# Narrow projections with high and low weights side by side, and a later-keys product in two split passes

## What was changed

In both narrow projections the high and low weights of a contraction tile stand side by side as one stationary operand, and two matmuls take the place of three; the product of the two low parts is thereby computed too. The two halves of the result, now on different partitions, are added later: by the gates' second product, whose weights are loaded twice, and by a float32 matmul with two stacked identities, which takes the place of a transpose. The sums over later keys take fp32r operands: ScalarE writes the high part of the terms, VectorE the low part, and TensorE makes two passes of two matmuls where there were three float32 ones.

```diff
-        narrow_hi = sb("narrow_hi", [P, KT * ROPE], F32R)
-        narrow_lo = sb("narrow_lo", [P, KT * ROPE], F32R)
+        narrow = sb("narrow", [P, KT * 2 * ROPE], F32R)
+        narrow_hi, narrow_lo = narrow[:, 0:KT * ROPE], narrow[:, KT * ROPE:]
...
+        tri_r, one_r = narrow_hi[:, 768:896], narrow_hi[:, 896:1024]
+        s_hi, s_lo = ([w[:, 384 * i:384 * i + 384] for i in range(2)] for w in (narrow_hi, narrow_lo))
...
-            sp.dma_start(g_alpha, gla_alpha_up[0]).then_inc(alpha_landed, 16)
+            for r in range(2):
+                sp.dma_start(g_alpha[GR * r:GR * r + GR, :], gla_alpha_up[0]).then_inc(alpha_landed, 16)
...
# ScalarE, two_heads
-                for s in (4, 5, 6):
+                for s in (4, 5):
                     piece(b, s)
+                for par in range(2):
+                    act.wait_ge(ssel_ready, i * 2 + (par + 1))
+                    a.activation(s_hi[par], sp_[par], ACT.Copy).then_inc(shi_ready, 1)
+                piece(b, 6)
                 for par in range(2):
                     act.wait_ge(sarg_done, i * 2 + (par + 1))
                     a.activation(sa[par], ps[:, 6 + par, 0:384], ACT.Exp).then_inc(sw_ready, 1)
...
# VectorE, two_heads
-                ahead(i * 2 + (B_MIX + 1))
+
+                def keys_rest():
+                    for par in range(2):
+                        dve.wait_ge(shi_ready, i * 2 + (par + 1))
+                        v.tensor_tensor(s_lo[par], sp_[par], s_hi[par].bitcast(F32), ALU.subtract).then_inc(slo_ready, 1)
+
+                ahead(i * 2 + (B_MIX + 1), between={2: [keys_rest]})
...
# TensorE
-            def narrow(out_, hi, lo, n, ks):
+            def both_parts(out_, n, ks):
 
                 for k in ks:
-                    w = slice(n * k, n * k + n)
-                    m.matmul(out_, hi[:, w], a_hi[:, k, :], start=k == 0, stop=False)
-                    m.matmul(out_, lo[:, w], a_hi[:, k, :], start=False, stop=False)
-                    ins = m.matmul(out_, hi[:, w], a_lo[:, k, :], start=False, stop=k == KT - 1)
+                    w = narrow[:, 2 * n * k:2 * n * k + 2 * n]
+                    m.matmul(out_, w, a_hi[:, k, :], start=k == 0, stop=False)
+                    ins = m.matmul(out_, w, a_lo[:, k, :], start=False, stop=k == KT - 1)
                 return ins
...
-                        pe.wait_ge(ssel_ready, i * 2 + (par + 1))
-                        z, s = ps[:, 6 + par, :], sp_[par]
-                        m.matmul(z[:, 0:256], neg_tri[:, :], s[:, 0:256], start=False, stop=False, skip_group_check=True)
-                        m.matmul(z[:, P:256], neg_one[:, :], s[:, 256:384], start=False, stop=False, skip_group_check=True)
-                        m.matmul(z[:, 256:384], neg_tri[:, :], s[:, 256:384], start=False, stop=True,
-                                 skip_group_check=True).then_inc(sarg_done, 1)
+                        pe.wait_ge(slo_ready, i * 2 + (par + 1))
+                        z = ps[:, 6 + par, :]
+                        for s in (s_hi[par], s_lo[par]):
+                            m.matmul(z[:, P:256], one_r, s[:, 256:384], start=False, stop=False, skip_group_check=True)
+                            ins = m.matmul(z[:, 0:384], tri_r, s, start=False, stop=s is s_lo[par], skip_group_check=True)
+                        ins.then_inc(sarg_done, 1)
...
                     for t in range(T):
-                        ins = m.transpose(ps[:, 7, 256 + ROPE * t:256 + ROPE * t + ROPE], kr_t[:, P * t:P * t + P], ident[0:ROPE, 0:ROPE])
+                        ins = m.matmul(ps[:, 7, 256 + ROPE * t:256 + ROPE * t + ROPE], kr_t[:, P * t:P * t + P], ident_two[:, :],
+                                       start=True, stop=True)
                     ins.then_inc(kr_back, 1)
```

More of the change, by code:

```diff
@@ L143, in build @@
         kr_raw = even[:, 5120:6144]
-        kr_hi, kr_lo = narrow_hi[:, :], narrow_lo[:, :]
+        kr_two_parts = narrow[:, :].rearrange("p (k a n) -> p k a n", k=KT, a=2)
+        kr_hi, kr_lo = kr_two_parts[:, :, 0, :], kr_two_parts[:, :, 1, :]
         lat = even[:, 0:2048].rearrange("p (t n) -> p t n", t=T)
@@ L165, in build @@
         ga_raw = work[:, 3072:3072 + KT * GR]
-        ga_hi, ga_lo = narrow_hi[:, 0:KT * GR], narrow_lo[:, 0:KT * GR]
+        ga_two_parts = narrow[:, 0:KT * 2 * GR].rearrange("p (k a n) -> p k a n", k=KT, a=2)
+        ga_hi, ga_lo = ga_two_parts[:, :, 0, :], ga_two_parts[:, :, 1, :]
         g_b = work[:, 2048:3072]
@@ L171, in build @@
         g_bias = work[:, 4096:4608]
-        g_alpha = work[0:GR, 4608:5120]
+        g_alpha = work[0:2 * GR, 4608:5120]
         att_junk = work[:, 2048:2304]
         g_e2 = g_b
+        tri_r, one_r = narrow_hi[:, 768:896], narrow_hi[:, 896:1024]
+        s_hi, s_lo = ([w[:, 384 * i:384 * i + 384] for i in range(2)] for w in (narrow_hi, narrow_lo))
         sa = [work[:, 2048 + 768 * i:2432 + 768 * i] for i in range(2)]
@@ L180, in build @@
         rope_m2 = work[:, 3328:3584]
-        kr_t = work[0:ROPE, 3584:3840]
+        kr_t = work[:, 3584:3840]
         kr_tok = work[:, 3840:3968].rearrange("p (t n) -> p t n", t=T)
         ident = sb("ident", [P, P])
+        ident_two = sb("ident_two", [P, ROPE])
         tri16 = sb("tri16", [P, P])
@@ L202, in build @@
         rstd = sb("rstd", [P, 24])
-        ga_t = work[0:GR, 2048:2048 + T * P]
+        ga_t = work[0:2 * GR, 2048:2048 + T * P]
         idle = sb("idle", [P, 2])
@@ L228, in build @@
         sarg_done, sw_ready, swm_ready, sy_done, sy_ready = (sem(n) for n in ("sarg_done", "sw_ready", "swm_ready", "sy_done", "sy_ready"))
+        ones_ready, shi_ready, slo_ready = sem("ones_ready"), sem("shi_ready"), sem("slo_ready")
         ang_ready, trig_ready = sem("ang_ready"), sem("trig_ready")
@@ L485, in stream_sums @@
                 step(g.tensor_tensor(ssum[:, dst:dst + 2], v[:, :, 0], v[:, :, 1], ALU.add))
+            g.tensor_tensor(ident_two[:, :], ident[:, 0:ROPE], ident[:, ROPE:P], ALU.add).then_inc(consts, 1)
             pool.sem_inc(res_added, 2)
@@ L608, in _ @@
                     act.wait_ge(ga_landed, 16)
-                    a.activation(ga_hi, ga_raw, ACT.Copy).then_inc(ga_ready, 1)
+                    a.activation(ga_hi, ga_raw.rearrange("p (k n) -> p k n", k=KT), ACT.Copy).then_inc(ga_ready, 1)
                 if s == 2:
@@ L682, in two_heads @@
                 a.activation(gate, gate, ACT.Silu).then_inc(silu_ready, 1)
+            act.wait_ge(gat_done, 1)
+            act.wait_ge(consts, 10)
+            a.activation(tri_r, neg_tri[:, :], ACT.Copy).then_inc(ones_ready, 1)
+            a.activation(one_r, neg_one[:, :], ACT.Copy).then_inc(ones_ready, 1)
             two_heads(0, {1: [lambda: heads_out(C_MIX - 1)]})
@@ L729, in kr_weights @@
                 act.wait_ge(kr_landed, 16)
-                a.activation(kr_hi, kr_raw, ACT.Copy).then_inc(krw_ready, 1)
+                a.activation(kr_hi, kr_raw.rearrange("p (k n) -> p k n", k=KT), ACT.Copy).then_inc(krw_ready, 1)
             ahead(B_LAT + 1, between={4: [kr_weights]})
@@ L744, in kr_taken @@
                 act.wait_ge(kr_done, 1)
-                a.activation(kr_t, ps[0:ROPE, 7, 0:T * P], ACT.Copy).then_inc(kr_out, 1)
+                a.activation(kr_t, ps[:, 7, 0:T * P], ACT.Copy).then_inc(kr_out, 1)
             def kr_turned():
@@ L895, in _ @@
                     dve.wait_ge(ga_ready, 1)
-                    v.tensor_tensor(ga_lo, ga_raw, ga_hi.bitcast(F32), ALU.subtract).then_inc(ga_ready, 1)
+                    v.tensor_tensor(ga_lo, ga_raw.rearrange("p (k n) -> p k n", k=KT), ga_hi.bitcast(F32), ALU.subtract).then_inc(ga_ready, 1)
                 if s == 2:
@@ L939, in gates_taken @@
                 dve.wait_ge(gat_done, 1)
-                v.tensor_copy(ga_t, ps[0:GR, 6, 0:T * P]).then_inc(gat_ready, 1)
+                v.tensor_copy(ga_t, ps[0:2 * GR, 6, 0:T * P]).then_inc(gat_ready, 1)
             def gates_biased():
@@ L1044, in kr_weights @@
                 dve.wait_ge(krw_ready, 1)
-                v.tensor_tensor(kr_lo, kr_raw, kr_hi.bitcast(F32), ALU.subtract).then_inc(krw_ready, 1)
+                v.tensor_tensor(kr_lo, kr_raw.rearrange("p (k n) -> p k n", k=KT), kr_hi.bitcast(F32), ALU.subtract).then_inc(krw_ready, 1)
             ahead(B_LAT + 1, between={5: [kr_weights]})
@@ L1264, in gates_down @@
                 ks = range(PK * j, PK * j + PK)
-                return narrow(ps[0:GR, 6, 0:T * P], ga_hi, ga_lo, GR, ks)
+                return both_parts(ps[0:2 * GR, 6, 0:T * P], GR, ks)
             def first_chunk(j):
@@ L1289, in gates_up @@
                 pe.wait_ge(gat_ready, 1)
-                pe.wait_ge(alpha_landed, 16)
+                pe.wait_ge(alpha_landed, 32)
                 for t in range(T):
@@ L1354, in _ @@
                     heads_transposed(c - 1, 0, U_QK + c - 1)
-            pe.wait_ge(consts, 11)
+            pe.wait_ge(ones_ready, 2)
             def two_heads(i, before=None):
@@ L1479, in rotary_keys @@
```

(6 more changed lines are left out.)

## What the kernel has to compute

```python
def stick_breaking_attention(q, k, v):          # 8 heads of 128, layer 0
    ...
        z = jnp.einsum('bhqd,bhkd->bhqk', q_blk, kh).astype(jnp.float32) * scale
        mask = key_pos[None, :] < q_pos[:, None]
        log_stay = jnp.where(mask, jax.nn.log_sigmoid(-z), 0.0)
        later = lax.cumsum(log_stay, axis=3, reverse=True) - log_stay
        w = jnp.where(mask, jnp.exp(jax.nn.log_sigmoid(z) + later), 0.0)
    ...
def even_layer(x, norm_g, w_in, alpha_up, alpha_bias, gla_norm_g, w_out):
    h = rmsnorm(x, norm_g)
    z = h @ w_in
    ... # ga: 16 columns of z
    log_f = jax.nn.log_sigmoid((ga @ alpha_up + alpha_bias).astype(jnp.float32)) / GLA_GATE_NORM
    ...
def odd_layer(x, positions, norm_g, w_in, q_norm_g, w_q_up, kv_norm_g, w_kv_up, w_out):
    h = rmsnorm(x, norm_g)
    q_lat, kv_lat, k_rope, gate = jnp.split(h @ w_in, _split_points(ODD_SIZES), axis=-1)   # k_rope: 64 columns
    ...
    k_rope = apply_rope(k_rope, cos, sin)
```

## The kernel as it stood

| what | value |
|---|---|
| median of 3 runs | 827.33 us (827.25 to 827.43) |
| the profiled execution | 827.48 us, span 825.5 us |
| TensorE (PE) busy | 807.1 us, 98% of the span |
| VectorE (DVE) busy | 458.8 us, 56% |
| ScalarE (ACT) busy | 407.7 us, 49% |
| GpSimd (POOL) busy | 110.2 us, 13% |
| granted TensorE clock, mean | 0.998 |

### One profiled run, no edit

The page is one execution under the profiler, slowest core; times in us unless marked ns, Lnnn a source line. Parts: engine busy times, 40 slices in busy tenths (PEclk is TensorE's granted clock), DMA queues, the critical chain, the costliest instruction groups (busy, mean ns, idle before and its releaser), DMA issues.

```text
span 825.5 us, 11915 instructions
## 1 busy us (share of the span) xinstructions
PE 807.1 (98%) x4221; PEld 689.7 (84%) x4221; DVE 458.8 (56%) x650; ACT 407.7 (49%) x604; POOL 110.2 (13%) x200
## 2 busy tenths in 40 slices
PE   5999999999999999999999999999999999999996
PEld 4878888888888888887888888888899999988885
DVE  4565665655445454555545655354657776765554
ACT  4664344345445455545345554445456555544443
POOL 5400212210001000022000010041000000000222
PEclk9999999999999999999999999999999999999999
DMA  8855565656665666552557566566555345435522
GB/s 276 304 149 163 156 162 144 179 153 179 176 180 157 179 180 172 179 172 93 189 188 225 159 192 187 152 178 192 165 160 159 112 134 189 149 121 177 185 71 102
DMA packets 76939, 139.07 MB, mean 168 GB/s; under 512 B 8872, under 2 KB 13136, under 8 KB 76768
## 3 DMA queue, kind: packets, MB, share of 16 engines
q1 hardware_dynamic: 76320, 137.44, 55.9%
q10 hardware_dynamic: 576, 1.05, 0.4%
HBM read 136.37 MB, written 2.10 MB: 168 GB/s over the span
## 4 chain that ended last, share of the span: by engine, by line
PE 95%; DVE 2%; issue 1%; ACT 1%; DMA 0%; POOL 0%; POOLq 0%; DVEq 0%; ACTq 0%
PE ps L1202 24%; PE ps L1204 24%; PE ps L1203 24%; PE ps L1513 2%; PE ps L1512 2%; PE ps L1514 2%; PE ps L1223 2%; PE ps L1327 2%; PE ps L1595 1%; PE ps L1556 1%; PE ps L1555 1%; PE ps L1554 1%; PE ps L1566 1%; PE ps L1284 1%; DMA xs<-in_x 0%
## 5 line engine op out<-in xcount | busy, mean ns | idle before, releaser
L845 DVE TENSOR_TENSOR w_lo<-raw,w_hi 128x1024 fp32r<-128x1024 f32 x240 | 302.2, 1260 | 312.5 <-ACT w_hi L549 307.9
L549 ACT ACTIVATE w_hi<-raw 128x1024 fp32r<-128x1024 f32 x236 | 250.0, 1059 | 311.7 <-PE ps L1204 300.1
L1202 PE MATMUL ps<-w_hi,a_hi 128*128 128x512 f32 x880 | 347.7, 395 | 3.5 <-DVE a_lo L880 3.0
L1204 PE MATMUL ps<-w_hi,a_lo 128*128 128x512 f32 x880 | 343.9, 391 | 0.0
L1203 PE MATMUL ps<-w_lo,a_hi 128*128 128x512 f32 x880 | 343.6, 390 | 0.0
L1202 PEld LDWEIGHTS ps<-w_hi,a_hi 128*128 128x128 f32 x880 | 165.8, 188 | 38.1 <-DVE a_lo L880 3.1
L1204 PEld LDWEIGHTS ps<-w_hi,a_lo 128*128 128x128 f32 x880 | 165.7, 188 | 35.1
L1203 PEld LDWEIGHTS ps<-w_lo,a_hi 128*128 128x128 f32 x880 | 165.9, 189 | 32.9
L1512 PE MATMUL ps<-a_hi,w_hi 128*128 128x256 f32 x160 | 45.8, 286 | 0.0
L1513 PE MATMUL ps<-a_hi,w_lo 128*128 128x256 f32 x160 | 45.3, 283 | 0.0
L1514 PE MATMUL ps<-a_lo,w_hi 128*128 128x256 f32 x160 | 45.3, 283 | 0.0
(11 more groups left out here) (229 smaller groups left out, 778.1 us busy)
## 6 DMA issues: line engine op xcount, KB each, us to landing
raw<-in_w_in_even SPq DMA_DIRECT2D x112, 512.0 KB, 3.7
raw<-in_w_in_odd SPq DMA_DIRECT2D x48, 512.0 KB, 3.7
raw<-in_w_out_even SPq DMA_DIRECT2D x32, 512.0 KB, 3.9
raw<-in_w_out_odd SPq DMA_DIRECT2D x32, 512.0 KB, 3.7
raw<-in_w_kv_up SPq DMA_DIRECT2D x16, 512.0 KB, 3.7
raw<-in_w_q_up SPq DMA_DIRECT2D x16, 384.0 KB, 3.3
xs<-in_x SPq DMA_DIRECT2D x6, 256.0 KB, 6.5
even<-in_final_norm SPq DMA_DIRECT2D x1, 1024.0 KB, 6.2
```

The lines of the kernel that those rows point to most:

```text
L549: return a.activation(w_hi[:, ring, 0:w], raw[:, s, 0:w], ACT.Copy)
L845: return v.tensor_tensor(w_lo[:, ring, 0:w], raw[:, s, 0:w], w_hi[:, ring, 0:w].bitcast(F32), ALU.subtract)
L1202: m.matmul(acc, a_hi[:, k, tok], hi, start=first, stop=False)
L1204: ins = m.matmul(acc, a_lo[:, k, tok], hi, start=False, stop=last)
```

## On the chip

The kernel now needs 0.6% less time.

The kernel after the change takes 822.45 us (822.19 to 822.81 over four runs) against 827.35 us before: 4.9 us less, ratio 0.994 with an interval of 0.9928 to 0.9952. The profiled execution of after is the one of 822.81 us, its span 820.8 us.

A forecast was written before the change was run, and what follows sets the result against it. TensorE was taken to bound the kernel, without gaps at the changed places. Its terms, 1.8 + 1.8 - 0.1 + 2.4 to 3.3, gave 5.9 to 6.8 us off 827.33: 821.2 us expected, between 819.6 and 823.6.

The forecast's parts named there:

- The sum: Whole kernel: 1.8 + 1.8 - 0.1 + 2.4 to 3.3 us, giving 5.9 to 6.8 us off 827.33 us.
- The three gains: TensorE's savings: rotary keys 1.8 us, gates 1.8 us, sums over later keys 2.4 to 3.3 us.
- short matmuls as dear as the float32 ones: Later keys: a short fp32r matmul costs 0.22 us, so eight heads win only 0.7 us, 4.2 in all.
- The two narrow projections, to the gates and to the rotary keys, lose a third of their products, 1.8 us each.: Gates and rotary keys on TensorE: 16 of 48 products go in each, saving 1.8 us each.
- wider stationary operands should not matter: Narrow projections: wider stationary operands cost nothing, since weight loads overlap the matmul before.
- The stacked identities add 0.1 us.: TensorE: the matmul with stacked identities adds about 0.1 us.
- The sums over later keys give back 2.4 to 3.3 us.: Later keys on TensorE: two passes make 0.46 to 0.56 us, saving 0.3 to 0.4 us per head over eight.
- held up by the weight load: Later keys: the weight load sets the 128-column matmul's cost, 0.11 us, the upper end of 0.06 to 0.11.
- The split on ScalarE and VectorE has room.: Later keys: two short operations of about half a microsecond on each engine fit before TensorE comes for the sums.
- the feared wait of 2 us a pair: Later keys: ScalarE's late high parts make TensorE stand over 2 us before each of four groups, 829.5 us; slower 0.03.

## Review

### Why the prediction was right

The change removes matmuls from TensorE, which works without a gap at these places, and the end moves by what they cost. That is the main cause, and it is shown: with only the narrow projections changed the kernel took 823.92 us against 827.51 us for the kernel before measured beside it (3.6 us less), with only the sums over later keys changed 825.91 us (1.6 us less), and together the change brings 4.9 us, from 827.35 to 822.45 us. The forecast was 821.2 us, between 819.6 and 823.6.

The mechanism was right, but that the time fell inside the range was in part luck. The sum gave 5.9 to 6.8 us, and 4.9 us lies outside that. The three gains do add up to 5.9 us in the traces; a wait that the forecast had at nothing then took 0.91 us back. The range had room for it because it reached past the 4.2 us of another risk, short matmuls as dear as the float32 ones, which did not come true.

- *The two narrow projections, to the gates and to the rotary keys, lose a third of their products, 1.8 us each.* The gates lost 1.84 us (eight groups of products, 0.70 us each before and 0.47 after). The rotary keys lost 1.61 us (5.44 to 3.83 us). The step "wider stationary operands should not matter" was off by 0.2 us: a product of 256 columns took 0.113 us with 64 stationary columns and 0.120 us with 128. That the width alone does this is not shown, since the gates' products took 0.117 us with 16 stationary columns before and with 32 after.
- *The stacked identities add 0.1 us.* They added nothing that shows: from the last matmul ahead of them to the second one behind them it was 0.93 us before (544.17 to 545.10) and 0.91 us after (539.39 to 540.30).
- *The sums over later keys give back 2.4 to 3.3 us.* They gave 2.44 us, 0.61 for each of the four pairs of heads, the low end. A pass, one fp32r matmul of 128 columns and one of 384, costs 0.2875 us on the mean over the four of a pair. With the product of 128 columns left out a pass takes 0.175 us, so the short one costs 0.11 us: not the 0.06 us of its columns, and not the 0.22 us of the float32 product that it replaces. The bound "held up by the weight load", 0.56 us for two passes, was the right one; the forecast was put between both. That it is the weight load which holds the matmul up was not taken apart.
- *The split on ScalarE and VectorE has room.* Right: the low parts were ready at 208.81 us and TensorE came at 210.79 us, so the feared wait of 2 us a pair did not come.
- *What the sum lacked.* TensorE's wait for the two constant matrices, ahead of the first pair of heads, was counted as nothing. Before, it asked for matrices that GpSimd had made long ago; now the same place asks for ScalarE's rounded copies, which stand in ScalarE's queue behind an operation that copies TensorE's last transposes out. The matmul behind these transposes started 0.89 us later than it would have, and the place took 2.01 instead of 1.10 us: 0.91 us lost. With only this wait moved to the first use of the copies, the gap was gone and the kernel took 821.45 us, 6.1 us less than before, where the change as made takes 822.45 us. That is most of the 1.25 us by which the forecast was too low; the rest is the dear end of the short matmul and the rotary keys' slower products.

The Trainium skill, "TensorE: Matmul & The Clock Gate", section "Back-to-back issue gap", says that in a stream of weight loads and matmuls the spacing is set by both, and that at 128 columns a count by columns comes out too low (about 56 ns counted, 81 measured there). The direction agrees with this case, where 128 columns cost 0.11 us instead of 0.06. The Trainium skill's 131 ns for 512 columns, in the same section, does not: the fp32r matmuls of 512 columns here start 0.227 us apart, and the measurement decides.

### What to carry to other kernels

On an engine that never stands, price a change by the distance between starts over the whole group, with the matmul behind it included, and add the groups up. A short matmul is priced by leaving it out, since the start behind it comes early and the one after that late. When an operand gets a new maker, look at where the old wait stands: a wait that cost nothing for a constant can hold the engine up once another queue has to produce it, and it belongs at the first use.

### What was not expected of the hardware

- A matmul of 128 fp32r columns ahead of one of 384 costs 0.11 us, as leaving it out shows, though the next starts 0.06 us after it: a pair for 512 columns takes 0.2875 us, a single matmul of 512 columns 0.227 us.
- A product of 256 columns took 0.117 us with 16 or 32 stationary columns, 0.113 us with 64 and 0.120 us with 128. What makes the difference stays open.
- Behind float32 products or transposes the first fp32r matmul is followed only after 0.31 us, behind fp32r products after 0.23 us. This looks like a cost of 0.1 us for the change of kind, but that matmul also starts only 0.03 us after the last record ahead of it. The two distances together are 0.34 us, and a record of 128 columns and a matmul of 512 take as much elsewhere (0.11 and 0.23 us), so the change of kind itself cost about 0.01 us.
